# Two stages of decode attention in four steps for each pair of samples instead of five

## The diff under test

A round has 4 steps instead of 5. The transposes of P stay in the first steps, but the value products of pair p - 1, which M did all in its last step behind the scores of pair p and D in its last three, now go one step behind their transposes, between the scores. In M the transposed keys of the next pair come one step sooner, so three of the four latent chunks turned ahead, not one, are copied in front of the exponentials on ScalarE. In D the second half of the scores moves from step 1 to step 2, two of the four key chunks of a pair are turned inside its own round, the maxima of banks 2 and 3 go to the end of the round, the exponentials follow after the last step instead of in step 2, and the copies of keys and of transposed P are dealt out between ScalarE and VectorE. The transposes of the outputs go to the last step.

```diff
--- before.py
+++ after.py
@@ -2598,36 +2598,34 @@
     flat = T.ps[:, :, :].rearrange("p b c -> p (b c)")
     stage = 1 if M else 2
     PAIRS = DEC_B // 2
+    STEPS = 4
     scale = 1.0 if M else D_SCALE
     rows_of = lambda b: slice(64 * b, 64 * b + 64)
 
 
 
-    STEPS = 5
-    if M:
-        TURN = [(0, 1), (2,), (3, 4), (), ()]
-        VALUES = [(), (), (), (), (0, 1, 2, 3, 4)]
-    else:
-        TURN = [(0, 1), (2, 3, 4), (), (), ()]
-        VALUES = [(), (), (0, 1), (2,), (3, 4)]
-    O_STEP = 1
+    TURN = [(0, 1), (2,), (3, 4), ()]
+    VALUES = [(), (0, 1), (2,), (3, 4)]
+    O_STEP = 3
 
     def turned_in(p, s):
-
-        if p >= PAIRS or not M or s > 1:
-            return []
-        return [("c", 8 * p + 4 + 2 * s + b) for b in range(2)]
-
-    def turned_ahead(p, s):
 
         if p >= PAIRS:
             return []
         if M:
-            return {2: [("k", 2 * p + b) for b in range(2)], 4: [("c", 8 * p + b) for b in range(2)],
-                    5: [("c", 8 * p + 2 + b) for b in range(2)]}.get(s, [])
-        return {2: [("k", 4 * p), ("k", 4 * p + 1)], 3: [("k", 4 * p + 2)], 4: [("k", 4 * p + 3)]}.get(s, [])
-
-    order = [j for s in range(2, 6) for j in turned_ahead(0, s)]
+            return [("c", 8 * p + 4 + 2 * s + b) for b in range(2)] if s < 2 else []
+        return [("k", 4 * p + 2 + b) for b in range(2)] if s == 0 else []
+
+    def turned_ahead(p, s):
+
+        if p >= PAIRS:
+            return []
+        if M:
+            return {2: [("k", 2 * p + b) for b in range(2)], 3: [("c", 8 * p + b) for b in range(2)],
+                    4: [("c", 8 * p + 2 + b) for b in range(2)]}.get(s, [])
+        return [("k", 4 * p + b) for b in range(2)] if s == 3 else []
+
+    order = [j for s in range(2, 5) for j in turned_ahead(0, s)]
     for p in range(PAIRS + 1):
         for s in range(STEPS):
             order += turned_in(p, s)
@@ -2636,11 +2634,11 @@
             if p > 1 and s == O_STEP:
                 order.append(("o", p - 2))
             order += turned_ahead(p + 1, s)
-        order += turned_ahead(p + 1, 5)
+        order += turned_ahead(p + 1, 4)
     order.append(("o", PAIRS - 1))
     jobs, na, nd = {}, 0, 0
     for q, j in enumerate(order):
-        who = {"c": "A", "k": "A" if M or j[1] < 4 else "D", "p": "A", "o": "A" if M else "O"}[j[0]]
+        who = {"c": "A", "k": "A" if M or j[1] % 2 == 0 else "D", "p": "A" if M or j[-1] % 2 else "D", "o": "A" if M else "O"}[j[0]]
         if who == "A":
             na += 1
         if who == "D":
@@ -2864,35 +2862,34 @@
             e.matmul(T.ps[:, 2, 0:DEC_T], sameT[0:DEC_T, n, :], upto[0:DEC_T, 0:DEC_T], start=False, stop=True)\
              .then_inc(S.rank_ps, 1)
 
-        for s in range(2, 6):
+        for s in range(2, 5):
             for j in turned_ahead(0, s):
                 turn(j)
         left_before(e)
         for p in range(PAIRS + 1):
             for s in range(STEPS):
-                if p < PAIRS and M and s < 4:
+                if p < PAIRS and M:
                     if s == 0:
                         rotary_scores(p)
                     latent_scores(p, s)
-                elif p < PAIRS and not M and s < 2:
-                    head_scores(p, s)
-                if p < PAIRS and s == (3 if M else 1):
+                elif p < PAIRS and s % 2 == 0:
+                    head_scores(p, s // 2)
+                if p < PAIRS and s == 3:
                     new_scores(p)
                 for j in turned_in(p, s):
                     turn(j)
                 if p > 0:
                     for g in TURN[s]:
                         turn_p(p - 1, g)
+                    for g in VALUES[s]:
+                        values(p - 1, g)
                 if p > 1 and s == O_STEP:
                     turn_o(p - 2)
+                if M and p == PAIRS and s == 1:
+                    turn_same()
                 for j in turned_ahead(p + 1, s):
                     turn(j)
-                if p > 0:
-                    for g in VALUES[s]:
-                        values(p - 1, g)
-                if M and p == PAIRS and s == 2:
-                    turn_same()
-            for j in turned_ahead(p + 1, 5):
+            for j in turned_ahead(p + 1, 4):
                 turn(j)
         if M:
             rank_same()
@@ -2974,29 +2971,30 @@
                         pt_out(e, p - 1, g, "A")
                 if p > 1 and s == O_STEP:
                     latents(p - 2) if M else mix_out(e, p - 2)
-                ahead_keys = turned_ahead(p + 1, s)
-                if M and s == 4:
-                    key_out(e, ahead_keys[0], "A") if ahead_keys else None
-                if p < PAIRS and s == (4 if M else 2):
-                    e.wait_ge(S.nmax_done, p + 1)
-                    if p > 0:
-                        e.wait_ge(S.bank_ps, jobs[("p", p - 1, 4)][0] + 1)
-                        e.wait_ge(S.rinv_done, 2 * p)
-                    for half, c in enumerate((slice(0, 1024), slice(1024, SKEYS))):
-                        e.activation(Pb[:, c], flat[:, c], ACT.Exp, bias=st[:, 1:2], scale=scale,
-                                     accum_out=st[:, 8 + half:9 + half]).then_inc(S.exp_done, 1)
-                for j in ahead_keys[1 if M and s == 4 else 0:]:
+                for j in turned_ahead(p + 1, s):
                     key_out(e, j, "A")
-                if not M and p == PAIRS and s == 1:
+                if not M and p == PAIRS and s == 2:
 
                     e.wait_ge(S.v_done, 15)
                     split_ahead[0](e)
-                if M and p == PAIRS and s == 2:
+                if M and p == PAIRS and s == 1:
                     e.wait_ge(S.same_ps, 1)
                     e.activation(sameT[:, 0:HPAST // P, :].rearrange("p c q -> p (c q)"), flat[:, 0:HPAST], ACT.Copy)\
                      .then_inc(S.same_out, 1)
                     e.activation(sameT[0:DEC_T, HPAST // P, :], T.ps[0:DEC_T, 2, 0:P], ACT.Copy).then_inc(S.same_out, 1)
-            for j in turned_ahead(p + 1, 5):
+            if p == PAIRS:
+                continue
+            ahead_keys = turned_ahead(p + 1, 4)
+            for j in ahead_keys[:1]:
+                key_out(e, j, "A")
+            e.wait_ge(S.nmax_done, p + 1)
+            if p > 0:
+                e.wait_ge(S.bank_ps, jobs[("p", p - 1, 4)][0] + 1)
+                e.wait_ge(S.rinv_done, 2 * p)
+            for half, c in enumerate((slice(0, 1024), slice(1024, SKEYS))):
+                e.activation(Pb[:, c], flat[:, c], ACT.Exp, bias=st[:, 1:2], scale=scale,
+                             accum_out=st[:, 8 + half:9 + half]).then_inc(S.exp_done, 1)
+            for j in ahead_keys[1:]:
                 key_out(e, j, "A")
         if M:
             latents(PAIRS - 1)
@@ -3114,18 +3112,14 @@
                 if p > 0:
                     for g in TURN[s]:
                         pt_out(e, p - 1, g, "D")
-                if p > 0 and s == (1 if M else 0):
+                if p > 0 and s == 1:
                     weight_sum(p - 1)
                 if p > 1 and s == O_STEP and not M:
                     mix_out(e, p - 2)
                 if p < PAIRS:
-                    for g in ((s - 1,) if 0 < s < 4 else ()) if M else ((0, 1), (2, 3), (), (), ())[s]:
+                    for g in ((s - 1,) if s > 0 else ()) if M else ((0, 1) if s == 2 else ()):
                         part_max(p, g)
-                if p < PAIRS and s == (4 if M else 1):
-                    if M:
-                        part_max(p, 3)
-                    whole_max(p)
-                if M and p < PAIRS - 1 and s < 4:
+                if M and p < PAIRS - 1:
                     for _ in range(4):
                         step()
                 if M and p == PAIRS - 1 and s == 2:
@@ -3134,6 +3128,10 @@
                     key_out(e, j, "D")
                 if not M and p == PAIRS and s == 3:
                     split_ahead[1](e)
+            if p < PAIRS:
+                for g in (3,) if M else (2, 3):
+                    part_max(p, g)
+                whole_max(p)
             if p > 0:
                 output(p - 1)
         if M:
```

## What the kernel has to compute

```python
# MLA heads ("M"): scores over latent (128) and rotary (32) keys
s = (einsum('bqhr,bkr->bhqk', ql, c_kv) + einsum('bqhd,bkd->bhqk', qp, k_pe)) * scale
s = where(key_pos <= pb[:, None, :, None], s, -inf)
o_lat = einsum('bhqk,bkr->bqhr', softmax(s, axis=-1), c_kv)
# DSA heads ("D"): each query attends to the top_k keys of an indexer score
_, sel = lax.top_k(where(key_pos <= pb[..., None], score, -inf), top_k)
k, v = gather_kv(sel)
s = einsum('bqhd,bqkd->bqhk', qa, k) * (64 ** -0.5)
o_a = einsum('bqhk,bqkd->bqhd', softmax(s, axis=-1), v)
```

## The kernel as it stood

| quantity | value |
|---|---|
| median of 3 runs | 2835.57 us (2828.2 to 2835.97) |
| profiled execution | 2828.2 us, span 2826.5 us |
| TensorE matmul busy | 2621.0 us (93%) |
| VectorE busy | 1808.3 us (64%) |
| ScalarE busy | 1202.4 us (43%) |
| GpSimd busy | 1071.6 us (38%) |
| exponentials of line 2986, M, first and last start | 791.7 and 2262.6 us, 16 of them in both layers |
| exponentials of line 2986, D, first and last start | 882.6 and 2324.5 us, 16 of them in both layers |
| window 770 to 875 us (M, layer 0) | TensorE busy 80.10, VectorE 76.76, ScalarE 42.30 us |
| window 875 to 925 us (D, layer 0) | TensorE busy 38.14, VectorE 25.87, ScalarE 18.19 us |

### Its profile

The page is one execution under the profiler, slowest core; times in us unless marked ns, Lnnn a source line. Parts: engine busy times, 40 slices in busy tenths (PEclk is TensorE's granted clock), DMA queues, the critical chain, the costliest instruction groups (busy, mean ns, idle before and its releaser), DMA issues. The chain is left out here.

```text
span 2826.5 us, 46543 instructions
## 1 busy us (share of the span) xinstructions
PE 2621.0 (93%) x16908; PEld 2217.4 (78%) x16924; DVE 1808.3 (64%) x2670; ACT 1202.4 (43%) x2271; POOL 1071.6 (38%) x850
## 2 busy tenths in 40 slices
PE   8999999888868999999999999998888789999997
PEld 8999879755545799998699998696555457999975
DVE  6776364468884487663697753644798845877536
ACT  5554233354433355542455542433544443555323
POOL 3554731231102155555355555312411022555633
PEclk9999999999989999999999999998999899999999
DMA  4333443310223323334533334524002233233344
GB/s 132 89 89 97 145 157 100 123 44 1 72 110 136 105 57 92 89 104 142 164 83 89 95 106 141 167 68 160 1 1 113 77 128 105 75 90 98 113 143 141
DMA packets 239764, 285.54 MB, mean 101 GB/s; under 512 B 12480, under 2 KB 205552, under 8 KB 233472
## 3 DMA queue, kind: packets, MB, share of 16 engines
q1 hardware_dynamic: 232704, 220.61, 25.6%
q0 software_dynamic: 6912, 62.92, 5.7%
HBM read 279.33 MB, written 3.88 MB: 100 GB/s over the span
## 5 line engine op out<-in xcount | busy, mean ns | idle before, releaser
L165 DVE TENSOR_TENSOR wlo<-raw,whi 128x1024 fp32r<-128x1024 f32 (+2 forms) x206 | 293.0, 1424 | 359.1 <-ACT whi L157 358.2
L157 ACT ACTIVATE whi<-raw 128x1024 fp32r<-128x1024 f32 (+2 forms) x206 | 215.2, 1047 | 464.8 <-PE ps L174 455.2
L936 PE MATMUL ps<-xth,pwh 128*128 128x296 f32 x1280 | 382.7, 299 | 4.4 <-ACT up L744 2.4
L938 PE MATMUL ps<-xth,pwl 128*128 128x296 f32 x1280 | 382.5, 299 | 0.0
L937 PE MATMUL ps<-xtl,pwh 128*128 128x296 f32 x1280 | 381.4, 298 | 0.0
L172 PE MATMUL ps<-whi,hth 128*128 128x512 f32 (+1 forms) x880 | 350.4, 398 | 9.4 <-DVE wlo L165 9.3
L174 PE MATMUL ps<-whi,htl 128*128 128x512 f32 (+1 forms) x880 | 347.1, 394 | 0.0
L173 PE MATMUL ps<-wlo,hth 128*128 128x512 f32 (+1 forms) x880 | 347.1, 394 | 0.0
L628 DVE TENSOR_TENSOR pwl<-wsum,pwh 128x512 fp32r<-128x512 f32 x240 | 182.3, 760 | 186.8 <-ACT pwh L624 183.6
L628 DVE TENSOR_TENSOR pwl<-raw,pwh 128x512 fp32r<-128x512 f32 x320 | 270.6, 848 | 11.6 <-ACT pwh L624 11.5
L878 POOL TENSOR_TENSOR wsum<-raw 128x512 f32<-128x512 f32 x80 | 104.5, 1306 | 441.8 <-DVE pwl L628 373.2
(11 more groups left out here) (444 smaller groups left out, 6492.2 us busy)
## 6 DMA issues: line engine op xcount, KB each, us to landing
raw<-in_ffn_w_in SPq DMA_DIRECT2D x176, 512.0 KB, 5.0
raw<-in_ffn_w_out SPq DMA_DIRECT2D x176, 512.0 KB, 3.2
raw<-in_w_o SPq DMA_DIRECT2D x16, 512.0 KB, 6.0
raw<-in_w_in SPq DMA_DIRECT2D x16, 507.0 KB, 3.7
gb<-in_ln_g SPq DMA_DIRECT2D x6, 512.0 KB, 5.9
gb<-in_ln_b SPq DMA_DIRECT2D x6, 512.0 KB, 6.9
raw<-in_w_in SPq DMA_DIRECT2D x8, 338.0 KB, 3.9
x<-in_x_prompt SPq DMA_DIRECT2D x3, 512.0 KB, 7.6
```

Source lines behind the costliest of these rows:

```text
L157: e.activation(dst, T.raw[:, s, 0:width], ACT.Copy).then_inc(S.hi_done, 1)
L165: e.tensor_tensor(w_lo, T.raw[:, s, 0:width], w_hi.bitcast(F32), ALU.subtract).then_inc(S.split_done, 1)
L936: e.matmul(out, w_hi, block_b(0, q, k), start=k == 0 and opens, stop=False, skip_group_check=not opens)
L938: mm = e.matmul(out, w_lo, block_b(0, q, k), start=False, stop=k == K2 - 1, skip_group_check=not opens)
```

## On the chip

New time over old: 1.0136, so slower.

The changed kernel takes 2873.61 us (median of 4 runs, 2868.62 to 2878.86) against 2835.77 us before (median of 4): the ratio of the means is 1.0136, 95% interval 1.0106 to 1.0166. It is slower by 38 us.

A forecast was written before the change was run, and what follows sets the result against it. VectorE was taken to pace M's first three pairs and TensorE to pace D, but for fetched pages. Two layers of -3.3 us (M) and +3.4 us (D) gave nothing measurable: 2836 us, expected between 2823 and 2852 us.

The forecast's parts named there:

- -3.3 us for the M stage: M, per layer: 4.8 us saved at three crossings between pairs, less 1.5 us lost at the last pair.
- +3.4 us for the D stage: D, per layer: -5.7 us for the page fetch, about -2.4 us for half-speed matmuls, +11.5 us for the exposed softmax.
- 1.6 us three times: M's three crossings: chunk copies moved in front of the exponentials save 1.6 us each, 4.8 us a layer.
- 1.5 us had been put down for the last pair: M's last pair, without top-k work to hide behind: values no longer fill its softmax, costing 1.5 us a layer.
- the page fetch hidden: D: pair 2's products in the new order hide the wait for stacked keys of fetched pages, -5.7 us a layer.
- the softmax laid open: D: maxima, small reductions and first exponential with little TensorE work beside them, 3 us at three crossings, 2.5 us at the last.
- The clock: D: matmuls that ran at half speed behind the stacked-key wait run faster, about -2.4 us a layer.
- strongest way to the other side: Softmax waits lower TensorE's clock, 2 us more at each of eight crossings: 2852 us; slower by over 0.3% had chance 0.33.
- fast end: Page fetch and M crossings count in full, copies hide the softmax: about 2824 us; faster by over 0.3% had chance 0.24.

## Review

### Why the prediction was wrong

The prediction was 2836 us (2823 to 2852), a sum of -3.3 us for the M stage and +3.4 us for the D stage in each of two layers. The kernel took 2873.6 us, slower by 1.36%.

**The main cause.** All of the loss lies in D, the second attention stage, and comes from two reorderings there that together leave TensorE without work while a softmax or a key copy runs: two of the four key chunks of a pair are turned inside its own round, and the second half of the scores comes later, with the exponentials behind the last step. D grew by 41.3 us over both layers: 26.0 us of TensorE idle, and 15.3 us in which TensorE was busy longer with the same matmuls, as it worked 49.4 us of D at half clock against 13.8 us before. With both orders undone (all four key chunks of a pair turned a round ahead and copied by the engines of before; both halves of the scores at the start of the round and the exponentials in its middle), while everything else of the change stayed, the kernel took 2838.5 us, a ratio of 1.0008 to the kernel before (0.9993 to 1.0024), and D was 126.7 us against 121.5 us before. With the keys alone put back it took 2855.8 us (ratio 1.0079, D 142.1 us), with the softmax alone 2868.8 us (ratio 1.0119, D 153.2 us). The two belong together: alone they give back 20.7 and 9.6 us of D, together 36.1 us. An early softmax needs turned keys to stand behind it, and it met a key copy queued behind the exponentials where the keys were late.

**M, the first attention stage, -3.3 us a layer: it was 0.** The stage took 161.1 us before and 161.6 us after, and a kernel with the four-step order for M alone measured 0.9994 (0.9973 to 1.0015). The mechanism at the crossings, from one pair of samples to the next, was seen rightly: in layer 0 the rotary scores now start 0.2 us behind the exponentials instead of 1.7 us, and the distance between exponentials fell from 25.9 to 24.4 us and from 23.7 to 22.8 us. But the saving was 1.4 and 0.9 us (1.0 and 0.8 us in layer 1), not 1.6 us three times, and from the third pair's exponentials to the end of M it took 1.7 us longer in layer 0 and 3.1 us in layer 1, where 1.5 us had been put down for the last pair. The terms were mis-sized and cancelled.

**D, the page fetch hidden, -5.7 us a layer: the saving came, but not for the reason given.** Before, TensorE waited 5.7 us in layer 0 and 3.6 us in layer 1 for the last pair's stacked keys; in the changed kernel these waits are gone. The prediction gave this to the products in their new place. With the products left there and the two other orders undone, TensorE waited 3.3 and 2.1 us for these keys again. What hid the fetch was the longer round: in layer 0, from the scores of the second pair to those of the third, it took 16.1 us in the changed kernel, 15.4 us with only the keys put back and 14.6 us with only the softmax put back, all without that wait; it took 11.6 us with both put back and 10.8 us in the kernel before, and there the wait came. So it is no gain that stands by itself.

**D, the softmax laid open, +11.5 us a layer: the mechanism right, the wait a little too small.** The three crossings waited 11.1 us (3.7 us each, predicted 3) and the last one 3.9 us (predicted 2.5), against 1.6 us before: +13.4 us in each layer.

**D, the keys: missed altogether, and this is the first step that failed.** The sum had no term for them, and with the keys alone put back D was 20.7 us shorter. Two of four chunks are now turned only after the first half of the scores, which for the first pair itself needs the bias that VectorE builds in 3.8 us. Before, both halves of the scores had their keys when the bias came; now transposes, copies and the second half follow it one after another. D's first exponential came 17.4 and 19.1 us after M's last product instead of 9.8 us in both layers: +16.9 us. Not all of this is the keys: with them alone put back it came after 13.4 us in both layers, so they account for 9.6 us, and the other 7.3 us went only when the softmax was put back too. The deal of copies by even and odd numbers also put chunk 1 on VectorE behind the bias, and the scores waited 4.9 us for it. The Trainium skill, "PSUM — Partial Sum Buffer", section "Engine vs sequencer instructions", says that the queues of ScalarE and VectorE are strictly first in, first out; the trace agrees, as this copy of 0.69 us began at 883.01 us, right behind the bias that it does not need. But that deal is not the main cost: with the first four copies put back on ScalarE alone the kernel still took 2870.8 us, as TensorE then waited for the bias.

**The clock, the second step that failed: predicted -2.4 us, it was +7.7 us a layer.** The sum took the clock as a gain, since one spell at half clock would go, and left its loss to the "strongest way to the other side", with 2 us for each of eight crossings and 2852 us in all. That way is part of what happened, and it was larger: the granted clock in D fell from 0.89 and 0.97 to 0.81 and 0.78, the score matmuls behind a wait took up to 1.98 us instead of 1.09 us, the key transposes behind them up to 1.92 us instead of 1.09 us. TensorE was busy 4.6 us longer in layer 0 and 10.7 us longer in layer 1. The Trainium skill, "TensorE: Matmul & The Clock Gate", section "HAM oscillation — how this bites in real kernels", describes a kernel whose every tile starts cold since a wait stands before it; the trace agrees at five of the six crossings, where the scores behind a wait of 3.7 us took 1.98 or 1.99 us, and not at the sixth, where they took 1.28 us.

The prediction's fast end, 2824 us, does not follow from its own terms either: it counts them for one layer, and for two they give 2813 us.

What stays open: 5.2 us of D that were left with both orders undone (values between the steps, copies of P on VectorE). TensorE's idle time there was not longer than before; it was busy 98.1 us instead of 91.4 us. The kernel's time with them is not to be told from that of before, so no price is given.

### What to carry to other kernels

For a loop that is pipelined over TensorE, write down for each wait of the next round what TensorE still has to do between the last scores and the first instruction that needs the exponentials: values that go "in between the scores" are taken out of that gap. Then do the same for the first round, where an operand that arrives late (here the bias) turns every transpose that is put behind it into latency. A gap can cost more than its length, through a slow stretch behind it: here 15.3 us of longer busy time came with 26.0 us of idle time.

### What was not expected

The same 3.7 us gap cost different amounts from one crossing to the next. In layer 0 the scores behind the second crossing took 1.28 us, partly at full clock (granted clock 0.80 over them), and in layer 1 those behind all three crossings 1.98 or 1.99 us:

```profile
912.03 1.28 PE L2783 MATMUL ps<-DkT,QA 64*64 64x512 f32 x8 [3.69 <-ACT DP L2995]
```

```profile
2336.89 1.99 PE L2783 MATMUL ps<-DkT,QA 64*64 64x512 f32 x8 [3.69 <-ACT DP L2995]
```

Over D as a whole TensorE was busy 51.9 us in layer 0 and 54.8 us in layer 1 with the same program. In the kernel before it had been the other way round, 47.3 and 44.1 us, so much of the difference between the two layers' losses (4.6 and 10.7 us) was there already.

Nor was it expected that moving the exponentials alone would give so little (D 153.2 us of 162.8 us): the gap closed on one edge and opened on another, behind a copy of 0.6 us.
